# Head norms rooted on a compact 64-column tile and spread by a 0/1 product, low parts and masks on VectorE alone

**Profiler page.** The page is one execution under the profiler, slowest core; times in us unless marked ns, Lnnn a source line. Parts: engine busy times, 40 slices in busy tenths (PEclk is TensorE's granted clock), DMA queues, the critical chain, the costliest instruction groups (busy, mean ns, idle before and its releaser), DMA issues.

```text
span 842.5 us, 15779 instructions
## 1 busy us (share of the span) xinstructions
PE 627.9 (75%) x7216; PEld 479.1 (57%) x7216; DVE 269.8 (32%) x427; ACT 169.8 (20%) x282; POOL 123.6 (15%) x95
## 2 busy tenths in 40 slices
PE   1798978588989888899998675756757566574755
PEld 1787867477769888886865443423434343342433
DVE  3516898863332745634223110100101001010011
ACT  3334533332323633442100000000000000000000
POOL 4512241243002233200000000000000000000000
PEclk9999999889999999989999898887887878789787
DMA  9504522020002694766989999999999999999993
GB/s 287 183 1 163 190 100 100 2 101 3 3 3 100 253 385 118 280 268 242 427 363 423 426 427 420 429 422 426 425 424 426 423 428 423 424 426 424 426 423 115
DMA packets 38655, 238.70 MB, mean 283 GB/s; under 512 B 5468, under 2 KB 7724, under 8 KB 22204
## 3 DMA queue, kind: packets, MB, share of 16 engines
q1 hardware_dynamic: 33000, 233.62, 67.9%
q10 hardware_dynamic: 4996, 2.90, 1.2%
q0 software_dynamic: 592, 1.16, 0.5%
HBM read 236.61 MB, written 1.06 MB: 282 GB/s over the span
## 4 chain that ended last, share of the span: by engine, by line
PE 42%; DMA 33%; DVE 11%; issue 8%; ACT 4%; ACTq 1%; POOL 0%; SPq 0%; DVEq 0%
DMA ring<-in_w_gate_dram 24%; PE bank L1308 13%; PE bank L1743 9%; DMA slab<-in_w_gate_dram 6%; PE bank L1735 3%; DMA ring<-in_w_in_dram 2%; PE bank L1769 2%; DVE wl L285 2%; ACT wh L278 2%; DVE ring L940 2%; PE bank L1710 1%; PE bank L1497 1%; PE bank L1512 1%; PE bank L1511 1%; PE bank L1778 1%
## 5 line engine op out<-in xcount | busy, mean ns | idle before, releaser
L1743 PE MATMUL bank<-ring,reg 128*32 128x256 f32 x1408 | 111.2, 484 | 83.0 <-issue 82.5
L1308 PE MATMUL bank<-xs,wh 128*128 128x256 f32 x768 | 149.4, 297 | 26.6 <-DVE wl L285 17.2
L1308 PEld LDWEIGHTS bank<-xs,wh 128*128 128x128 f32 x768 | 126.8, 202 | 32.1 <-DVE wl L285 18.7
L1743 PEld LDWEIGHTS bank<-ring,reg 128*32 128x32 f32 x1408 | 64.8, 138 | 127.7 <-issue 115.4
L1308 PE MATMUL bank<-xs,wl 128*128 128x256 f32 x384 | 112.4, 293 | 0.0
L1194 DVE TENSOR_TENSOR slab<-bank,reg 64x256 f32<-64x256 f32 x32 | 13.7, 427 | 276.8 <-ACT reg L763 276.8
L285 POOL TENSOR_TENSOR wl<-ring,wh 128x640 fp32r<-128x640 f32 x26 | 58.9, 2267 | 214.9 <-ACT wh L278 214.9
L1743 PE MATMUL bank<-slab,reg 128*32 128x256 f32 x640 | 55.1, 519 | 40.3 <-issue 40.3
L482 POOL TENSOR_TENSOR reg<-slab 128x256 f32<-128x256 f32 x32 | 19.7, 615 | 430.8 <-PE bank L1750 408.4
L763 ACT ACTIVATE reg<-bank 64x256 f32<-64x256 f32 x32 | 12.0, 375 | 349.7 <-PE bank L1743 349.7
L285 DVE TENSOR_TENSOR wl<-ring,wh 128x1408 fp32r<-128x1408 f32 (+1 forms) x28 | 59.2, 2125 | 68.0 <-ACT wh L278 67.8
(11 more groups left out here) (300 smaller groups left out, 792.9 us busy)
## 6 DMA issues: line engine op xcount, KB each, us to landing
ring<-in_w_gate_dram SPq DMA_DIRECT2D x22, 2048.0 KB, 33.6
ring<-in_w_up_dram SPq DMA_DIRECT2D x22, 2048.0 KB, 38.1
ring<-in_w_down_dram SPq DMA_DIRECT2D x22, 2048.0 KB, 39.6
ring<-in_w_in_dram SPq DMA_DIRECT2D x10, 2048.0 KB, 8.8
slab<-in_w_gate_dram SPq DMA_DIRECT2D x10, 2048.0 KB, 33.0
slab<-in_w_up_dram SPq DMA_DIRECT2D x10, 2048.0 KB, 37.5
slab<-in_w_down_dram SPq DMA_DIRECT2D x10, 2048.0 KB, 38.6
ring<-in_w_out_dram SPq DMA_DIRECT2D x2, 2048.0 KB, 9.8
```

Of the source, the lines that this page charges most:

```text
L1308: ins = pe.matmul(bank_ap, stat[a], mov[b], start=(first and i == 0 and fresh), stop=(last and i == 2), skip_group_check=True)
L1743: ins = pe.matmul(gu_bank[b][32 * j:32 * j + 32, 0:256], xt[k], w[:, k, 256 * (j % 2):256 * (j % 2) + 256], start=(k == 0), stop=(k == KD ...
```

**Old kernel.**

| | value |
|---|---|
| median of 3 runs | 842.42 us (842.42 to 844.43) |
| the profiled execution's own time | 844.28 us |
| its span | 842.5 us |
| granted TensorE clock, mean | 0.893 |
| PE, PEld busy | 627.9 us (75%), 479.1 us (57%) |
| DVE (VectorE) busy | 269.8 us (32%) |
| ACT (ScalarE) busy | 169.8 us (20%) |
| POOL (GpSimd) busy | 123.6 us (15%) |
| DMA share of the stretch 430 to 842 us | 0.97 |

**Computes.**

```python
kk = heads(k * k_k)
kk = kk / jnp.maximum(jnp.sqrt(jnp.sum(kk * kk, axis=-1, keepdims=True)), 1e-12)
...
y = rwkv7_scan(rh, heads(decay), kh, vh, -kk, kk * ah)
...
q = rms_norm(q.reshape(B_, S_, H, Dh), q_gain, QK_EPS).transpose(0, 2, 1, 3) * (Dh ** -0.5)
k = rms_norm(k.reshape(B_, S_, H, Dh), k_gain, QK_EPS).transpose(0, 2, 1, 3)
```

**Modification.** The sums of squares are formed with a 0/1 matrix (`ES`) of 32 columns per column tile, so that all 2048 head sums stand in a tile of 128 partitions (32 per chunk of 64 tokens) by 64 columns. Root and reciprocal run on that tile (`inv`). VectorE copies the four partition groups into the diagonal blocks of a cleared 128x256 tile (`IV`), and TensorE spreads it back to 128x1024 by the transposed 0/1 matrix (`BT`), which it forms once behind the first half. The squares move from GpSimd and VectorE to ScalarE. GpSimd loses its part of the low parts, of the level masks and of the key masks to VectorE. The folding of the masks moves ahead of the low parts of the halves 2 and 3.

```diff
+        inv = [masks[:, 3 + i, C:P] for i in range(3)]
+        BT = A(11552, CT, P)
+        IV = A(4096, 3, T)
+        ES = A(12064, 34 * CT)
...
-        def split_lo(eng, g, b, slot, kind, j, which):
-            n = 256 if kind == "cols" else 512
-            q = slice(0, n if isinstance(g, int) and g < 2 else LO_D * n // 16) if which == "lo_d" else slice(LO_D * n // 16, n)
+        def split_lo(eng, g, b, slot, kind, j):
             eng.wait_ge(s["hi"], g + 1)
-            eng.tensor_tensor(part_view(wl, b, kind)[:, :, q], half_view(slot, kind, j)[:, :, q],
-                              part_view(wh, b, kind)[:, :, q].bitcast(F32), ALU.subtract).then_inc(s[which], 1)
+            eng.tensor_tensor(part_view(wl, b, kind), half_view(slot, kind, j), part_view(wh, b, kind).bitcast(F32),
+                              ALU.subtract).then_inc(s["lo_d"], 1)
...
-            def square(i):
-                pool.wait_ge(s["projev"], 8 + 2 * i)
-                tf = (qb, kb)[i].rearrange("p c t -> p (c t)")
-                pool.tensor_tensor(sqb[:, i, :], tf, tf, ALU.mult).then_inc(s["sq"], 1)
-            pool.sem_inc(s["lo_p"], 2)
-            for g in range(2, 13):
-                pre_lo(pool, g, "lo_p")
...
+                if 6 <= g < 10:
+                    act.activation(sqb[:, g // 2 - 3, 512 * (g % 2):512 * (g % 2) + 512].rearrange("p (a t) -> p a t", a=2), src,
+                                   ACT.Square).then_inc(s["sq"], 1)
...
+            def key_squares():
+                act.wait_ge(s["kn"], KN_KK)
+                for ct in range(CT):
+                    act.activation(nr[:, ct, :], kk[:, ct, :], ACT.Square, scale=VT[:, V_KK + ct:V_KK + ct + 1])
+                    ins = act.activation(kn[:, ct, :], kk[:, ct, :], ACT.Copy, scale=VT[:, V_KK + ct:V_KK + ct + 1])
+                ins.then_inc(s["kn"], 1)
+            def root(i):
                 act.wait_ge(s["ssum"], i + 1)
-                for j, bank_i in enumerate((b0, b1)):
-                    act.activation(sqb[:, i, 512 * j:512 * j + 512], banks[bank_i][:, :], ACT.Sqrt, scale=1.0 / HD,
-                                   bias=eps).then_inc(s["qks"], 1)
+                act.activation(inv[1 + i], banks[0][:, 64 + 64 * i:128 + 64 * i], ACT.Sqrt, scale=1.0 / HD, bias=eps)\
+                   .then_inc(s["qks"], 1)
...
-                elif g == 7:
-                    act.wait_ge(s["rk_ss"], 1)
-                    for i in range(2):
-                        act.activation(nr[:, 2 * i:2 * i + 2, :], two(i), ACT.Sqrt).then_inc(s["rk_nr"], 1)
-                elif g == 9:
+                elif g == 8:
                     act.wait_ge(s["v_ch"], 1)
                     tokens(0, Vtok[:, 0, :], 0)
                     tokens(1, Vtok[:, 1, :], 1)
-                elif g == 10:
-                    root(0, 4, 5)
+                elif g == 9:
+                    root(0)
+                if g == 4:
+                    key_squares()
+                elif g == 5:
+                    act.wait_ge(s["kn"], KN_SUM)
+                    act.activation(inv[0], banks[0][:, 0:64], ACT.Sqrt).then_inc(s["kn"], 1)
                 elif g == 11:
-                    root(1, 0, 1)
+                    root(1)
...
+            link(dve.memset(ES, 0.0))
+            dve.tensor_copy(ES.rearrange("p (c n) -> p c n", c=CT)[:, :, 0:2], bcast(bones[:, HD - 1:HD + 1], 1, CT)).then_inc(s["bt"], 1)
...
+            dve.wait_ge(s["bt"], 2)
+            dve.tensor_copy(BT.rearrange("p c n -> p (c n)"), banks[3][:, :]).then_inc(s["bt"], 1)
+            dve.wait_ge(s["vecmm"], 1)
+            dve.tensor_tensor(R(O_B, NV, p1=H), banks[0][0:H, 0:NV], R(O_G + 384, NV, p1=H), ALU.add).then_inc(s["vec"], 1)
+            for g in range(2, 4):
+                pre_lo(dve, g)
...
-            for ct in range(CT):
-                ins = dve.tensor_scalar(kn[:, ct, :], kk[:, ct, :], VT[:, V_KK + ct:V_KK + ct + 1], None, ALU.mult)
-            link(ins)
-            dve.tensor_tensor(nr, kn, kn, ALU.mult).then_inc(s["rk_sq"], 1)
...
+            dve.wait_ge(s["kn"], KN_ROOT)
+            link(dve.tensor_scalar(inv[0], inv[0], 1e-12, None, ALU.max))
+            dve.memset(IV, 0.0)
+            link(dve.reciprocal(inv[0], inv[0]))
+            def diagonal(i):
+                for j in range(NQ):
+                    q = slice(32 * j, 32 * j + 32)
+                    ins = dve.tensor_copy(IV[q, i, C * j:C * j + C], inv[i][q, :])
+                return ins
+            diagonal(0).then_inc(s["kn"], 1)
...
-            dve.wait_ge(s["rk_nr"], 2)
-            link(dve.tensor_scalar(nr, nr, 1e-12, None, ALU.max))
-            link(dve.reciprocal(nr, nr))
-            link(dve.tensor_tensor(kn, kn, nr, ALU.mult))
+            pre_lo(dve, 9)
+            def halves_of(t, i):
+                return t[:, 2 * i:2 * i + 2, :], banks[4 + i][:, :].rearrange("p (a t) -> p a t", a=2)
+            dve.wait_ge(s["kn"], KN_SPREAD)
+            for i in range(2):
+                t, v = halves_of(kn, i)
+                ins = dve.tensor_tensor(t, t, v, ALU.mult)
+            link(ins)
+            dve.sem_inc(s["kn"], 1)
             link(dve.tensor_tensor(Bc, Bc, kn, ALU.mult))
...
+            def qk_root(i):
+                dve.wait_ge(s["qks"], 2 * i + 1)
+                link(dve.reciprocal(inv[1 + i], inv[1 + i]))
+                diagonal(1 + i).then_inc(s["qks"], 1)
+            qk_root(0)
...
-                dve.wait_ge(s["qks"], 2 * i + 2)
-                link(dve.reciprocal(sqb[:, i, :], sqb[:, i, :]))
-                tf = t.rearrange("p c t -> p (c t)")
-                dve.scalar_tensor_tensor(out=tf, in0=tf, scalar=gain, in1=sqb[:, i, :], op0=ALU.mult, op1=ALU.mult)                   .then_inc(s["qkn"], 1)
+                dve.wait_ge(s["qk_b"], i + 1)
+                for a in range(2):
+                    t_, v = halves_of(t, a)
+                    ins = dve.scalar_tensor_tensor(out=t_, in0=t_, scalar=gain, in1=v, op0=ALU.mult, op1=ALU.mult)
+                ins.then_inc(s["qkn"], 1)
+            def level_mask(L, b):
+                if L >= 1:
+                    dve.wait_ge(s["t1"], 2 * L + b - 1)
+                dve.tensor_tensor(NT[:, 4 * b:4 * b + 4], GR[:, 4 * b:4 * b + 4, :, 0, :],
+                                  bcast(bcast(masks[:, L + 1, 0:C], 1, 2), 1, 4), ALU.mult).then_inc(s["nt"], 1)
+            def key_mask(ct):
+                dve.wait_ge(s["gck"], 2 * (ct // 2) + 2)
+                v = GR[:, 2 * ct:2 * ct + 2, :, 2:4, :].rearrange("p h e y i -> p (h e) (y i)")
+                dve.tensor_tensor(v, v, bcast(causal, 1, 4), ALU.mult).then_inc(s["gsel"], 1)
             qk_norm(0, qb, gqk[:, 0:1])
+            qk_root(1)
+            qk_norm(1, kb, VT[:, V_KG:V_KG + 1])
...
+                dve.wait_ge(s["gcb"], 2 * b + 2)
+                level_mask(0, b)
             for b in range(2):
-                dve.wait_ge(s["gcb"], 2 * b + 2)
                 v = XX[:, 4 * b:4 * b + 4].rearrange("p h e x i -> p (h e) x i")[:, :, 1, :]
                 link(dve.tensor_tensor(v, GR[:, 4 * b:4 * b + 4, :, 0, :].rearrange("p h e i -> p (h e) i"),
                                        bcast(masks[:, 0, 0:C], 1, 8), ALU.mult))
                 dve.tensor_tensor(v, v, bcast(id64, 1, 8), ALU.add).then_inc(s["x0"], 1)
-            qk_norm(1, kb, VT[:, V_KG:V_KG + 1])
...
+                if L < LAST:
+                    level_mask(L + 1, 0)
+                    level_mask(L + 1, 1)
                 grow(L, 0)
                 hnorm(L)
                 grow(L, 1)
+                if L < 2:
+                    key_mask(2 * L)
+                    key_mask(2 * L + 1)
                 if L in LEVEL_LO:
-                    pre_lo(dve, LEVEL_LO[L], "lo_d")
+                    pre_lo(dve, LEVEL_LO[L])
...
+            def squares_of(src, lo):
+                for ct in range(CT):
+                    for j in range(NQ):
+                        ins = pe.matmul(banks[0][32 * j:32 * j + 32, lo:lo + C], ES[:, 32 * ct:32 * ct + 32],
+                                        src[:, ct, C * j:C * j + C], start=(ct == 0), stop=(ct == CT - 1), skip_group_check=True)
+                return ins
+            def spread(i):
+                for ct in range(CT):
+                    ins = pe.matmul(banks[4 + ct // 2][:, T * (ct % 2):T * (ct % 2) + T], BT[:, ct, :], IV[:, i, :],
+                                    start=True, stop=True)
+                return ins
             def head_sums(src, bank_0, bank_1):
...
+                    pe.wait_ge(s["bt"], 1)
+                    for ct in range(CT):
+                        for j in range(NQ):
+                            ins = pe.matmul(banks[3][32 * j:32 * j + 32, P * ct:P * ct + P], ES[:, 32 * ct:32 * ct + 32], ident,
+                                            start=True, stop=True)
+                    ins.then_inc(s["bt"], 1)
                 elif g == 1:
                     lora_in()
                 elif g == 3:
```

(116 more changed lines are left out.)

4 lines of the change are left out of this document (removed).

**Effect.** Change in run time: -2.4%.

| | before | after |
|---|---|---|
| median | 843.42 us (4 runs, 842.42 to 846.21) | 823.77 us (4 runs, 821.78 to 826.4) |
| span of the profiled execution | 842.5 us | 824.3 us |
| granted TensorE clock, mean | 0.893 | 0.908 |
| VectorE busy | 269.8 us | 255.3 us |
| GpSimd busy | 123.6 us | 37.8 us |

The ratio is 0.9763, with a 95% interval of 0.9732 to 0.9794: the change makes the kernel 2.4% faster, and the two profiled spans differ by 18.2 us.

What follows compares the result with a forecast made beforehand. The prediction took VectorE to bound the kernel between about 80 and 166 us. Its terms, -9 + 1.5 - 2.5 + 1 = -9, gave 833 us, range 825 to 841 us.

Steps and rivals of the forecast that it cites:

- VectorE bounds the kernel from 80 to 166 us: Between about 80 and 166 us VectorE, preparing head norms and low parts for the projections, sets the pace; 18 us leave it.
- The first reciprocal is absorbed, the last two pay, about 9 us by the first level: Up to the first level: TensorE mostly absorbs the first shortened reciprocal's gain, the last two pay; about 9 us gained.
- The transposed 0/1 blocks cost 1.5 us: Early, where TensorE is the limit, the transposed 0/1 blocks cost it about 1.5 us.
- In the levels about 2.5 us: In the levels the 2.61 us GpSimd mask behind a low part leaves the chain; about 2.5 us gained.
- Full low parts cost 0.5 us each, 3 us on the path, and 1 us behind the scan: Full-width low parts on VectorE cost about 0.5 us each, 3 us over those on the path, about 1 us behind the scan.
- Slower by waits at five places, 848 us: Projections wait in TensorE's order for ScalarE's squares and VectorE's roots, five places, 3 us each: 848 us; slower 0.08.

**Why the prediction was wrong.**

833 us were forecast, with a range of 825 to 841, and 823.77 us measured. The direction held; the gain was twice what was forecast. The spans fell by 18.2 us, against 9 forecast.

**Main cause of the outcome.** Taking GpSimd out of the low parts and the masks carries the larger part of the gain, and the compact norms show theirs only on top of it. With GpSimd relieved and the wide norms kept, the kernel took 833.61 us (ratio 0.987). With the compact norms and GpSimd's low parts and masks kept, it took 842.71 us (ratio 0.998, no gain that can be told from none). With both it takes 823.77 us (0.9763). In one profiled execution of each (for the wide norms with GpSimd relieved the slowest of four), in us:

| kernel | from the copy of half 6 to that of the first level's first product | from there to the copy of the third level's product |
|---|---|---|
| before | 63.3 | 34.5 |
| compact norms, GpSimd's low parts and masks kept | 65.6 | 28.2 |
| wide norms, low parts and masks on VectorE | 64.9 | 26.9 |
| after (both) | 61.8 | 17.9 |

Behind the first level's product each half of the change brings something, 6.3 and 7.6 us, and both together 16.6 of the whole 18.2 us. Ahead of it each half by itself makes the kernel longer, and only both together gain 1.5 us, which is no more than TensorE's clock moves by itself: two runs of the changed kernel, each with one reciprocal more, took 63.4 and 63.5 us there. GpSimd did its harm in two ways:

- Its order. The level masks stood behind two low parts of later projections, and those behind ScalarE's high parts. With only these two low parts given to VectorE the kernel took 838.49 us (0.9932), and the way from the second to the third level's product fell from 15.0 to 11.7 us; with all of GpSimd's part gone it is 10.0 us.
- Its hold on VectorE. With compact norms and GpSimd at work, four copies of 32x64 took 1.82 us instead of 0.79, a 128x1024 product 2.58 instead of 1.22, four 128x256 operations 3.73 instead of 1.14, each beside a GpSimd instruction, and ScalarE's copy of half 11 came 5.8 us later. By the Trainium skill, SBUF — State Buffer, section "SBUF: two separate sides", VectorE (for an instruction with two SBUF inputs, or in a mode that uses two ports) and GpSimd share one port pair under an exclusive lock, held for a whole instruction, so that the loser fully blocks. The traces agree: the product of 2.58 us began 1.5 us before the GpSimd low part beside it ended, and took 1.36 us more than its 1.22. Of the 5.8 us, 1.7 were there at the copy of half 10, 1.7 are a longer wait of TensorE for the slowed copies, and 2.0 are the products behind that wait, 4.2 us at a granted clock of 0.50 instead of 2.2 us at 1.00. The last 0.4 lie in the projection of half 11 itself. The 2.0 cannot be put down to GpSimd: in two other runs, without its low parts and masks, the same products also ran at 0.50, behind a wait of only 3.1 us.

The second contribution, 9.0 us given that GpSimd is relieved, is the key norm's place. In the kernel before it stood, 7.8 us long, between the first level's operands and the first scores; TensorE had 1.16 us of work in them, and then its granted clock was 0.50 for the scores (1.2 GHz). With short roots this norm fits ahead of the level, and the scores follow the level's product at clock 1.00.

Point by point:

- *VectorE bounds the kernel from 80 to 166 us.* It was busy for 31.3 of 33 us and the wide reciprocals stood in the chain. But the busy share misled: the copy of half 11 came only 1.2 us sooner when two reciprocals of 6.5 us were gone, because projections, the small products and waits in TensorE's and ScalarE's order end at nearly the same time. Put back one at a time as a reciprocal of the same size that nobody reads, they made the stretch up to the first level 1.7 us (first) and 1.6 us (second) longer, and the traces put this down to TensorE's clock, which was 0.50 for the products behind its 3.1 us wait, and not to the 6.5 us on VectorE.
- *The first reciprocal is absorbed, the last two pay, about 9 us by the first level.* The lead at the first level's product was 1.2 us; it was 9.9 us at the first exponent. The first and the second were absorbed, and the third alone paid, through what hung on it: 7 us of wait and 1.7 us of clock at the scores (4.7 against 3.0 us). Of the 7 us about 2 are GpSimd's: with it relieved and the wide norms kept, the scores came 5.7 us behind the level's product instead of 7.8. The clock had no term in the forecast: 1.7 us of the miss here, and more in the level behind.
- *The transposed 0/1 blocks cost 1.5 us.* 1.01 us in the chain.
- *In the levels about 2.5 us.* **This is the term that failed most.** From the first exponent to the third level's product it was 7.9 us (21.9 to 14.0), a miss of 5.4 us. From the second to the third level's product it was 5.0 us (15.0 to 10.0): the row of 2.61 us was only the mask at the end of the queue, and in front of it stood the 1.53 us low part and the wait for ScalarE's high part. From the first exponent to the second level's product it was 2.9 us (6.9 to 4.0): the same queue once more, and a TensorE that was still at the lower clock. With only the two low parts moved to VectorE this way took 5.4 us at a mean clock of 0.79, and with all of GpSimd's part gone 6.4 us at 0.65; how much is queue and how much clock was not separated.
- *Full low parts cost 0.5 us each, 3 us on the path, and 1 us behind the scan.* A full one took 2.29 us against a mean of 1.97 us, 0.3 us more; behind the scan nothing was lost (17.8 us of lead at half 12, 18.2 us at the end). The price came from one row of 2.46 us at 23 us, beside a GpSimd instruction that the change leaves there (2.70 us in the kernel after), and from a mean that held waits on GpSimd itself: the shared ones took 1.63 us undisturbed and up to 2.84. The size was a small error. The larger one is that relieving GpSimd was booked ahead of the levels as a cost whatever the norms: from half 6 to the first level's product it made the kernel with wide norms 1.6 us longer (63.3 to 64.9), and the one with compact norms 3.8 us shorter (65.6 to 61.8).
- *Slower by waits at five places, 848 us.* TensorE did wait, 3.1 us for VectorE's copies in front of the projection of half 11. With the sums and spreads behind the wait this took 4.0 of the 5.2 us of lead that the kernel had at half 10, and no more.

The three terms of the miss: 2.4 us up to the exponent (9.9 against 7.5, the forecast's 9 less its 1.5), 5.4 us in the levels, 1.4 us behind them; 9.2 us in all.

What stays open: the mask preparation that moved forward and the squares on ScalarE were not run by themselves; and why TensorE's clock fell behind the same 3.1 us wait in some executions and not in that of the kernel after.

**What to carry to other kernels.**

Before pricing work that moves off GpSimd, look at VectorE's instructions of one shape and compare the shortest with the mean: where the long ones lie beside GpSimd instructions, the difference is what GpSimd costs VectorE (here low parts of 1.63 us with a mean of 1.97). A chain row that ends a queue shows only the last item; look at the engine's timeline for what stood in front of it, and give an engine that serves the critical loop nothing that waits for another loop. And a long operation is worth what hangs on it: of three equal reciprocals in the chain two were covered by other engines' orders, and the third cost more than its length (9.0 us for 6.5), because the engine behind it fell to its lower clock. Last, an operation put back by itself must be followed through the trace: here the stretch grew by 1.6 us, and a clock that had fallen before the operation began was the reason.

**What the runs showed of the hardware.**

- A reciprocal of 128x1024 takes 6.54 us on VectorE and one of 128x64 0.50 to 0.55 us, about 6.4 ns a column plus little; a product of 128x1024 takes 1.22 us. By width alone 0.4 us had been estimated.
- VectorE's 16 prefix sums of 128x64 took 0.43 us each on average in the kernel before and 0.27 us after, in the same place and number; the difference comes and goes with GpSimd's part: with the compact norms and GpSimd at work they took 0.43 us again, with the wide norms and GpSimd relieved 0.27 us.
- A 128x512 mask took GpSimd 1.27 us and VectorE 0.69 us.
- After a stretch of 7.8 us in which TensorE worked for 1.16 us, its granted clock was 0.50 for the next 4.7 us of unbroken work.
- Behind a wait of 3.1 us for VectorE, TensorE did the same products in 2.2 us at a granted clock of 1.00 in one execution, and in 4.8 us at 0.50 in two others.
